# A layer with gathered experts: u rows fetched twelve rows ahead of v rows, the selection of experts in 20 parts between dot products, softmax by pairs of heads

## The chip, the cores and the metric

One core of one Trainium2 chip runs the whole program. The metric is the device time of one execution in microseconds (us). PE is TensorE (matmuls; PEld its weight loads), DVE is VectorE, ACT is ScalarE, POOL is GpSimd, SP is SyncE, which only issues DMAs.

## The reference

One layer over 256 tokens of width 2048, in float32: a short convolution and a chunked mLSTM with an output projection, then PEER (product-key retrieval), then a gate with per-layer embeddings (called PLE below), then a final RMSNorm. The change is in PEER, and touches the start of PLE:

```python
q = (xn @ wq).reshape(bsz, s, PEER_HEADS, 2, PEER_HALF)          # 8 heads
scores = jnp.einsum('bshpc,hpnc->bshpn', q, sub_keys)            # 128 keys in each half
s_top, i_top = lax.top_k(scores, PEER_TOPK)                      # 16 of 128, twice
cand_s = s_top[..., 0, :, None] + s_top[..., 1, None, :]         # 256 sums
best_s, pos = lax.top_k(cand_s, PEER_TOPK)                       # 16 of 256
idx = jnp.take_along_axis(cand_i, pos, axis=-1)                  # expert = 128 * first key + second key
gate = jax.nn.softmax(best_s, axis=-1)
a = jnp.einsum('thkd,td->thk', u_tab[idx], xt)                   # a dot product for each slot
w = jax.nn.gelu(a, approximate=False) * gt
out = jnp.einsum('thk,thkd->td', w, v_tab[idx])
```

Each token has 8 heads of 16 slots, and each slot needs one row of u_tab and one of v_tab (2048 floats each). The two tables have 16384 rows.

## The kernel before

Tokens lie on the 128 partitions, in two tiles (TT = 2). A slot of a tile is one u row and one v row for each of its 128 tokens: an indirect DMA of 128 x 8 KB = 1 MiB. There are 2 x 128 slots, so 256 u gathers and 256 v gathers, in groups of G = 4. Four buffers u_rows and four buffers v_rows, parts of the tile big, hold them.

Ahead of this stage, weights are streamed by SP through four buffers (raw and parts of big). ACT makes a high part w_hi of each (L761), POOL the rest w_lo (make_lo, L378), and PE multiplies three times. The last such product before the gathers is the query projection (blocks WQ0 to WQ0 + 3), after which scores gives the key scores of both tiles. V rows share memory with what these use, so no v row is gathered before the last scores are out; u rows may be gathered earlier.

What each engine does with the slots:

- POOL issues the gathers: gather_u a group of four at once (L386), as soon as the dot products of the group before have freed the four u buffers; gather_v one row at a time (L396), each after PE has used the v row four before it. In the loop u group g + 1 comes ahead of v group g.
- DVE computes the dot product of a u row with xn (L1257; it overwrites the u row), four in a row. It then copies the list of the next group's experts into idx_u (L1260), makes the four diagonal matrices of the group before (L1272, the tile v_diag, here parts of tmp) out of ident, act_now and gate_now, and copies idx_v (L1264).
- ACT computes Gelu of four dots (L887).
- PE adds a v row to the sums of its tile: four matmuls with the diagonal as weights (add_rows, L671). Each is recorded as two instructions, so a row is eight of them.

Selection (top_experts, L1174 to L1213) runs on DVE. The first four heads are selected two at a time while the query projection still runs. The other twelve are selected one at a time in the first twelve groups of the loop: after the dots and diagonals of a group DVE does a whole head of about 40 instructions, each step waiting for the one before. ACT copies the head's scores into scores_now first (L906). Softmax is done for four heads, and later for twelve at once (below_largest, Exp on ACT, over_sum).

Once the last query block is in, POOL issues the first v rows, makes w_lo of the first two quarters of PLE's w_gate, and goes into the loop. These two quarters were loaded before the gathers. In the second tile's rows PE transposes the first tile's normalised sums after eight rows and does its part of these two quarters after another eight.

What the loops say in DVE's order, in short:

```python
dot_products(0, par, i * 2 + (par + 2))
diagonals(1 - par, i * 2 + (par + 1))
v_list(par, i * 2 + (par + 2))
...
top_experts(1, lambda a, e: scores_now[:, e, :],
```

## Time and profile before

| | us |
|---|---|
| median of 3 runs | 2016.65 |
| the three runs | 2014.92, 2016.65, 2017.1 |
| span of the profiled execution | 2014.4 |
| PE busy | 1682.4 (84%) |
| DVE busy | 1010.1 (50%) |
| POOL busy | 1157.7 (57%) |
| ACT busy | 337.2 (17%) |
| software-made gathers, share of 16 DMA engines | 64.7% |

The span runs from the first to the last instruction of one execution, taken by the profiler; the time of a run is measured separately and has a little more around it. Busy shares are averages over stages with different limits, so they say little here: a stage has to be read by itself.

### The profile page before, as it was taken

What the parts mean: (1) busy time and instruction counts of PE and PEld (TensorE: products, weight loads), DVE (VectorE), ACT (ScalarE), POOL (GpSimd) and SP (SyncE); (2) the same over time, 40 slices, a digit from 0 to 9 for tenths busy, and PEclk for the clock granted to TensorE, in tenths of its full rate; (3) what the DMA queues carried; (4) which work ended last, traced back from release to release, by engine and by line L of the source; (5) the groups of instructions that cost most, each with busy time, mean ns of one, the idle gap of its engine ahead of it and who ended that gap; (6) DMA issues with size and microseconds to landing.
All of it is one profiled execution on the core that took longest, in us unless ns stands there. A gap on an engine that the chain in (4) does not pass through costs nothing. (4 is left out here: it accounts for less than half of the span.)

```text
span 2014.4 us, 19058 instructions
## 1 busy us (share of the span) xinstructions
PE 1682.4 (84%) x6271; PEld 1030.1 (51%) x6271; DVE 1010.1 (50%) x1767; ACT 337.2 (17%) x474; POOL 1157.7 (57%) x735
## 2 busy tenths in 40 slices
PE   7999999898975777777878787887888887878798
PEld 6988899787962332333333333343333333333376
DVE  3011410702688888875555555655464645455312
ACT  4334533343430000000000000100000000000144
POOL 4878688685775444445454545455555554555175
PEclk9999999998998888889888888999888898989899
DMA  7545455463568999999999999999999999999752
GB/s 268 179 156 188 131 192 178 148 213 133 173 243 358 396 390 382 372 394 423 422 422 422 422 422 422 422 421 421 422 422 422 422 422 422 422 422 422 282 208 84
DMA packets 133580, 658.92 MB, mean 327 GB/s; under 512 B 12300, under 2 KB 12580, under 8 KB 66980
## 3 DMA queue, kind: packets, MB, share of 16 engines
q0 software_dynamic: 73728, 536.90, 64.7%
q1 hardware_dynamic: 59668, 120.94, 17.8%
q8 instruction: 28, 0.46, 0.1%
q10 hardware_dynamic: 144, 0.52, 0.1%
q14 instruction: 12, 0.10, 0.0%
HBM read 656.23 MB, written 2.10 MB: 327 GB/s over the span
## 5 line engine op out<-in xcount | busy, mean ns | idle before, releaser
L671 PE MATMUL ps<-big,tmp 128*128 128x512 f32 x2048 | 1014.5, 659 | 278.3 <-DVE tmp L1272 278.3
L671 PEld LDWEIGHTS ps<-big,tmp 128*128 128x128 f32 x2048 | 428.7, 213 | 862.9 <-issue 533.9
L1257 DVE CUSTOM_DVE_ANT_0 big<-big,xn 128x2048 f32<-128x2048 f32 x256 | 597.8, 2346 | 451.1 <-DMA big<-in_peer_u,idx_u 444.5
L396 POOL DMA_INDIRECT big<-in_peer_v,idx_v x256 | 412.3, 1610 | 467.9 <-PE ps L671 439.9
L386 POOL DMA_INDIRECT big<-in_peer_u,idx_u x256 | 241.5, 944 | 177.8 <-DVE dots L1257 62.4
L378 POOL TENSOR_TENSOR w_lo<-big,w_hi 128x1024 fp32r<-128x1024 f32 x104 | 253.2, 2441 | 128.3 <-ACT w_hi L761 128.2
L378 POOL TENSOR_TENSOR w_lo<-raw,w_hi 128x1024 fp32r<-128x1024 f32 x104 | 249.0, 2403 | 65.2 <-ACT w_hi L761 65.1
L462 PE MATMUL ps<-xT_hi,w_lo 128*128 128x256 f32 x896 | 256.5, 286 | 5.8 <-DVE xT_lo L976 2.7
L466 PE MATMUL ps<-xT_hi,w_hi 128*128 128x256 f32 x896 | 255.4, 285 | 0.0
L464 PE MATMUL ps<-xT_lo,w_hi 128*128 128x256 f32 x896 | 255.3, 285 | 0.0
L887 ACT ACTIVATE act_now<-dots 128x4 f32<-128x4 f32 x64 | 13.1, 205 | 1083.7 <-DVE dots L1257 1083.7
L462 PEld LDWEIGHTS ps<-xT_hi,w_lo 128*128 128x128 f32 x896 | 173.9, 194 | 6.9 <-DVE xT_lo L976 2.9
L464 PEld LDWEIGHTS ps<-xT_lo,w_hi 128*128 128x128 f32 x896 | 174.0, 194 | 0.0
L466 PEld LDWEIGHTS ps<-xT_hi,w_hi 128*128 128x128 f32 x896 | 173.8, 194 | 0.0
L475 PE MATMUL ps<-w_hi,xT_lo 128*128 128x512 f32 x384 | 153.5, 400 | 6.1 <-DVE xT_lo L1156 3.9
L479 PE MATMUL ps<-w_hi,xT_hi 128*128 128x512 f32 x384 | 150.6, 392 | 0.0
L477 PE MATMUL ps<-w_lo,xT_hi 128*128 128x512 f32 x384 | 150.5, 392 | 0.0
L761 ACT ACTIVATE w_hi<-big 128x1024 fp32r<-128x1024 f32 x104 | 109.7, 1059 | 177.5 <-PE ps L466 95.7
L761 ACT ACTIVATE w_hi<-raw 128x1024 fp32r<-128x1024 f32 x104 | 109.5, 1059 | 173.7 <-PE ps L466 94.5
L1272 DVE TENSOR_SCALAR tmp<-ident,act_now,gate_now 128x128 f32<-128x128 f32 x256 | 71.9, 356 | 25.8 <-PE ps L671 13.8
L475 PEld LDWEIGHTS ps<-w_hi,xT_lo 128*128 128x128 f32 x384 | 72.9, 190 | 23.0 <-issue 5.3
L477 PEld LDWEIGHTS ps<-w_lo,xT_hi 128*128 128x128 f32 x384 | 73.0, 190 | 16.5 <-issue 1.4
(190 smaller groups left out, 721.1 us busy)
## 6 DMA issues: line engine op xcount, KB each, us to landing
raw<-in_w_in SPq DMA_DIRECT2D x28, 1024.0 KB, 5.1
big<-in_w_in SPq DMA_DIRECT2D x28, 1024.0 KB, 5.1
raw<-in_w_out SPq DMA_DIRECT2D x8, 1024.0 KB, 5.0
big<-in_w_out SPq DMA_DIRECT2D x8, 1024.0 KB, 5.0
raw<-in_peer_wq SPq DMA_DIRECT2D x8, 1024.0 KB, 5.1
big<-in_peer_wq SPq DMA_DIRECT2D x8, 1024.0 KB, 5.1
raw<-in_ple_w_gate SPq DMA_DIRECT2D x8, 1024.0 KB, 6.3
big<-in_ple_w_gate SPq DMA_DIRECT2D x8, 1024.0 KB, 5.0
```

The costliest lines, as they stand in the source:

```text
L378: pool.tensor_tensor(w_lo[buffer][:, :, :], raw[slot][:, part * KH:(part + 1) * KH, :], w_hi[buffer][:, :, :].bitcast(F32), ALU.subtract). ...
L386: pool.indirect_dma_start(out=u_rows[s], out_offset=None, in_=u_tab[:, :], in_offset=bass.IndirectOffsetOnAxis(ap=idx_u[par][:, s:s + 1], ...
L396: pool.indirect_dma_start(out=v_rows[s], out_offset=None, in_=v_tab[:, :], in_offset=bass.IndirectOffsetOnAxis(ap=idx_v[par][:, s:s + 1], ...
L462: nc.tensor.matmul(out_c, lo[:, k, c * P:(c + 1) * P], xT_hi[:, kk, :], start=(kk == 0 and c % 2 == 0), stop=False)
L464: nc.tensor.matmul(out_c, hi[:, k, c * P:(c + 1) * P], xT_lo[:, kk, :], start=False, stop=False)
L466: last = nc.tensor.matmul(out_c, hi[:, k, c * P:(c + 1) * P], xT_hi[:, kk, :], start=False, stop=(kk == KT - 1 and c % 2 == 1))
L475: nc.tensor.matmul(ps[2 * b + t][:, :], xT_lo[:, kk, t * P:(t + 1) * P], hi[:, k, :], start=(j == 0 and k == 0), stop=False)
L477: nc.tensor.matmul(ps[2 * b + t][:, :], xT_hi[:, kk, t * P:(t + 1) * P], lo[:, k, :], start=False, stop=False)
L479: last = nc.tensor.matmul(ps[2 * b + t][:, :], xT_hi[:, kk, t * P:(t + 1) * P], hi[:, k, :], start=False, stop=(j == HALVES * RING - 1 and ...
L671: last_mm = nc.tensor.matmul(ps[4 * t + n][:, :], v_diag[s], v_rows[s][:, n * NB:(n + 1) * NB], start=False, stop=True, skip_group_check=True)
L761: nc.scalar.activation(w_hi[(HALVES * slot + part) % SPLIT][:, :, :], raw[slot][:, part * KH:(part + 1) * KH, :], ACT.Copy).then_inc(hi_re ...
L1257: v.tensor_tensor_reduce(out=u_rows[s], in0=u_rows[s], in1=xn[:, t, :], scale=1.0, scalar=0.0, op0=ALU.mult, op1=ALU.add, accum_out=dots[p ...
```

## The change

The order of the gathers: POOL first gathers twelve u rows, some of them between the last make_lo of the query projection. Then, row by row, it issues v row k and u row k + 12. The gathers take their lists straight from the tile expert, so that idx_u and idx_v are gone. All these loops are written out, row by row, on POOL, DVE and ACT; PE keeps its loops.

DVE does eight dot products ahead, then for each row k the dot product of row k + 8, the diagonal of row k, and one part of a selection. Heads are selected in pairs, all eight pairs the same way; the first two still before the gathers. A pair is divided into 20 parts (best_scores, best_keys, best_sums, best_places and the rest of choose), and one row in 21 has none, so the six other pairs take rows 0 to 125. There is no scores_now and no copy into it. The diagonals lie in tiles that were in use only earlier, so tmp serves selection alone.

Softmax goes by pairs: DVE gives the negative of the largest value (neg_top), ACT does Exp with it as bias for each of two heads and sums in the same instruction (exp_gates), and DVE takes the reciprocal and multiplies (over_sum).

PLE's first two quarters: loaded only when 96 v rows are used and six pairs chosen, behind the gain row ple_rows; their w_hi on ACT and w_lo on POOL come at rows 139 to 158, and no longer ahead of the loop. PE transposes the first tile after 16 rows of the second and does its part of these quarters after 32.

```diff
--- before.py
+++ after.py
@@ -52,11 +52,22 @@
 KH = KQ // 2
 HALVES = 2
 SPLIT = 4
-EARLY = 4
-UNITS = TT * PH - EARLY
-UNIT_STEPS = 29
+SLOTS_ALL = TT * SLOTS
+PAIR = 2
+PAIRS = TT * PH // PAIR
+PAIR_SLOTS = PAIR * TOPK
+PARTS = 20
+U_AHEAD = 12
+PLE_EARLY = (150, 158)
+DOTS_AHEAD = 8
 Q_AT, B_AT, GATES_AT = 3072, 0, 7168
 BLOCKS_OUT, BLOCKS_WQ, BLOCKS_PLE = 4, 4, 4
+
+
+def choosing(k):
+
+    pair, part = 2 + k // (PARTS + 1), k % (PARTS + 1)
+    return (pair, part) if pair < PAIRS and part < PARTS else (None, None)
 
 
 class Count:
...
-        v_diag = [tmp[:, i * P:(i + 1) * P] for i in range(G)]
-        below_top = tmp[:, 512:512 + UNITS * TOPK]
...
+        v_diag = [tri, last_row, mask[:, :], ones[:, :]]
+        dots = sb("dots", [P, SLOTS_ALL])
+        stack = dots[0:TAPS * CT, 0:P]
...
-        expert = sb("expert", [P, TT * SLOTS + 2 * G], U32)
+        expert = sb("expert", [P, TT * SLOTS], U32)
+        neg_top = sb("neg_top", [P, TT * PH])
         gate = sb("gate", [P, TT * SLOTS])
         gate_sum = sb("gate_sum", [P, TT * PH])
         gate_inv = sb("gate_inv", [P, TT * PH])
-        idx_u = [sb(f"idx_u{i}", [P, G], U32) for i in range(2)]
-        idx_v = [sb(f"idx_v{i}", [P, G], U32) for i in range(2)]
-        gate_now = [sb(f"gate_now{i}", [P, G]) for i in range(2)]
-        dots = [sb(f"dots{i}", [P, G]) for i in range(2)]
-        act_now = [sb(f"act_now{i}", [P, G]) for i in range(2)]
+        act_out = scores0[:, 0, 0:2, :].rearrange("p a n -> p (a n)")
...
+            sp.wait_ge(chosen, 6)
+            sp.wait_ge(v_used, G + 96)
+            sp.dma_start(ple_rows, g_ple.to_broadcast([P, D])).then_inc(gain_in[2], 16)
             for j in range(2):
                 load(j, PLE0 * RING + j, w_gate, j, 0)
-            sp.wait_ge(now_used, UNITS + 1)
-            sp.dma_start(ple_rows, g_ple.to_broadcast([P, D])).then_inc(gain_in[2], 16)
...
-            def gather_u(par, g):
-                pool.wait_ge(idx_u_ready, g + 1)
-                pool.wait_ge(u_used, g * G + G)
+            def gather_u(k):
+
+                if k % PAIR_SLOTS == 0:
+                    pool.wait_ge(chosen, k // PAIR_SLOTS + 1)
+                pool.wait_ge(u_used, k + 1)
                 pool.sem_inc(passed_p, 1)
-                for s in range(G):
-                    pool.indirect_dma_start(
-                        out=u_rows[s], out_offset=None, in_=u_tab[:, :],
-                        in_offset=bass.IndirectOffsetOnAxis(ap=idx_u[par][:, s:s + 1], axis=0),
-                    ).then_inc(u_in[s], 16)
-
-            def gather_v(par, g):
-                pool.wait_ge(idx_v_ready, g + 1)
-                for s in range(G):
-                    pool.wait_ge(v_used, g * G + (s + 1))
-                    pool.sem_inc(passed_p, 1)
-                    pool.indirect_dma_start(
-                        out=v_rows[s], out_offset=None, in_=v_tab[:, :],
-                        in_offset=bass.IndirectOffsetOnAxis(ap=idx_v[par][:, s:s + 1], axis=0),
-                    ).then_inc(v_in[s], 16)
-
-            with pool.Fori(0, PLE0 - 1) as i:
+                pool.indirect_dma_start(
+                    out=u_rows[k % G], out_offset=None, in_=u_tab[:, :],
+                    in_offset=bass.IndirectOffsetOnAxis(ap=expert[:, k:k + 1], axis=0),
+                ).then_inc(u_in[k % G], 16)
+
+            def gather_v(k):
+
+                pool.wait_ge(v_used, k + 1)
+                pool.sem_inc(passed_p, 1)
+                pool.indirect_dma_start(
+                    out=v_rows[k % G], out_offset=None, in_=v_tab[:, :],
+                    in_offset=bass.IndirectOffsetOnAxis(ap=expert[:, k:k + 1], axis=0),
+                ).then_inc(v_in[k % G], 16)
+
+            with pool.Fori(0, PLE0 - 2) as i:
                 for j in range(RING):
                     make_lo(i * RING + j, j)
-            gather_u(0, 0)
             for j in range(RING):
+                make_lo((PLE0 - 2) * RING + j, j)
+            for k in range(0, 4):
+                gather_u(k)
+            for j in range(RING - 1):
                 make_lo((PLE0 - 1) * RING + j, j)
-            gather_u(1, 1)
+            for k in range(4, 6):
+                gather_u(k)
+            make_lo((PLE0 - 1) * RING + 3, 3)
+            for k in range(6, U_AHEAD):
+                gather_u(k)
             pool.wait_ge(lo_ready, HALVES * RING * (PLE0 + 1))
-            gather_v(0, 0)
-            for j in range(2):
-                make_lo(PLE0 * RING + j, j)
-            with pool.Fori(1, TT * GROUPS // 2) as i:
-                for par in range(2):
-                    gather_u(par, i * 2 + par)
-                    gather_v(1 - par, i * 2 + (par - 1))
-            gather_v(1, TT * GROUPS - 1)
+            for k in range(SLOTS_ALL):
+                gather_v(k)
+                if k + U_AHEAD < SLOTS_ALL:
+                    gather_u(k + U_AHEAD)
+                if k in PLE_EARLY:
+                    make_lo(PLE0 * RING + PLE_EARLY.index(k), PLE_EARLY.index(k))
...
-                    add_rows(1, GROUPS // 2, GROUPS // 2 + 1)
+                    add_rows(1, GROUPS // 2, GROUPS // 2 + 2)
                     transpose_norm(2, (0,))
-                    add_rows(1, GROUPS // 2 + 1, GROUPS // 2 + 2)
+                    add_rows(1, GROUPS // 2 + 2, GROUPS // 2 + 4)
                     pe.wait_ge(xT_v, 2 * 8 + 4)
                     for j in range(SPLIT):
                         wait_half(0, PLE0, j)
                         token_half(0, 0, j, j // HALVES)
-                    add_rows(1, GROUPS // 2 + 2, GROUPS)
+                    add_rows(1, GROUPS // 2 + 4, GROUPS)
...
+            def exp_gates(b):
+
+                act.wait_ge(top_ready, b + 1)
+                for a in range(PAIR):
+                    head, per_head = b * PAIR + a, slice((b * PAIR + a) * TOPK, (b * PAIR + a + 1) * TOPK)
+                    last = nc.scalar.activation(gate[:, per_head], gate[:, per_head], ACT.Exp,
+                                                bias=neg_top[:, head:head + 1],
+                                                accum_out=gate_sum[:, head:head + 1])
+                last.then_inc(gate_exp, 1)
...
-                hi_quarters(at_m + (1 if m else 0), at_m + RING)
+                hi_quarters(at_m + (1 if m else 0), at_m + RING - (2 if m == BLOCKS_WQ - 1 else 0))
...
-                if m == 2:
-                    gates_of(0, EARLY)
...
+            def group(g):
+
+                act.wait_ge(u_used, G + (g + 1) * G)
+                mine = slice(g * G, (g + 1) * G)
+                nc.scalar.activation(act_out[:, mine], dots[:, mine], ACT.Gelu).then_inc(act_ready, 1)
...
+            exp_gates(0)
+            exp_gates(1)
+            group(0)
+            group(1)
+            for k in range(SLOTS_ALL):
+                pair, part = choosing(k)
+                if part == 15:
+                    exp_gates(pair)
+                if k % G == G - 1 and k + DOTS_AHEAD < SLOTS_ALL:
+                    group((k + DOTS_AHEAD) // G)
+                if k == SLOTS + 7:
+                    sums_squared(0)
+                if k == SLOTS + 11:
+                    hi_quarters(PLE0 * RING, PLE0 * RING + 1)
+                if k == SLOTS + 15:
+                    transposes_hi(2, range(4))
+                if k == SLOTS + 19:
+                    hi_quarters(PLE0 * RING + 1, PLE0 * RING + 2)
...
+            wide = [P, PAIR, TOPK, TOPK]
+            cand = tmp[:, 0:PAIR * CAND].rearrange("p (h c) -> p h c", h=PAIR)
+            hot = tmp[:, PAIR * CAND:2 * PAIR * CAND].rearrange("p (h k a) -> p h k a", h=PAIR, k=TOPK)
...
+            def best_scores(pair, half):
+
+                for a in range(PAIR):
+                    for e in range(2):
+                        step.done(v.max(top_s[:, a, e, half], scores_of(pair, a, e)))
...
+            def choose(pair, part):
+
+                to = slice(pair * PAIR_SLOTS, (pair + 1) * PAIR_SLOTS)
+                e = (part - 13) // 3
+                if part == 0:
+                    step.wait()
+                    best_scores(pair, first)
...
+                elif part == 11:
+                    step.wait_apart(passed_v)
+                    step.done(v.tensor_scalar(pos_a[:, :, :], pos[:, :, :], 4, None, ALU.logical_shift_right))
+                    step.done(v.tensor_scalar(pos_b[:, :, :], pos[:, :, :], TOPK - 1, None, ALU.bitwise_and))
+                    step.done(v.tensor_copy(gate[:, to], best[:, :, :].rearrange("p h k -> p (h k)")))
+                    v.tensor_scalar(neg_top[:, pair * PAIR:(pair + 1) * PAIR], best[:, :, 0], -1.0, None, ALU.mult)\
+                        .then_inc(top_ready, 1)
...
+                elif part == 19:
                     step.wait()
...
+                    v.scalar_tensor_tensor(out=expert[:, to], in0=sel[0][:, :, :].rearrange("p h k -> p (h k)"),
+                                           scalar=float(NK), in1=sel[1][:, :, :].rearrange("p h k -> p (h k)"),
+                                           op0=ALU.mult, op1=ALU.add).then_inc(chosen, 1)
...
+                dve.wait_ge(gate_exp, pair + pairs)
+                step.done(v.reciprocal(gate_inv[:, heads], gate_sum[:, heads]))
...
+            def dot_product(k):
+
+                dve.wait_ge(u_in[k % G], k // G * 16 + 16)
+                v.tensor_tensor_reduce(out=u_rows[k % G], in0=u_rows[k % G], in1=xn[:, k // SLOTS, :], scale=1.0,
+                                       scalar=0.0, op0=ALU.mult, op1=ALU.add,
+                                       accum_out=dots[:, k:k + 1]).then_inc(u_used, 1)
+
+            def diagonal(k):
+
+                if k % G == 0:
+                    dve.wait_ge(act_ready, k // G + 1)
+                if k % PAIR_SLOTS == 0:
+                    step.wait()
+                dve.wait_ge(v_used, k + 1)
+                v.tensor_scalar(v_diag[k % G], ident[:, :], act_out[:, k:k + 1], gate[:, k:k + 1],
+                                ALU.mult, ALU.mult).then_inc(diag_ready, 1)
...
+            for pair in range(2):
+                dve.wait_ge(scores_out, 2 + (pair + 1))
...
+                for part in range(PARTS):
+                    choose(pair, part)
+            for k in range(DOTS_AHEAD):
+                dot_product(k)
+            over_sum(0, 2)
+            dve.wait_ge(scores_out, 2 + BLOCKS_WQ)
+            for k in range(SLOTS_ALL):
+                if k + DOTS_AHEAD < SLOTS_ALL:
+                    dot_product(k + DOTS_AHEAD)
+                diagonal(k)
+                pair, part = choosing(k)
+                if pair is not None:
+                    choose(pair, part)
+                    if part == PARTS - 1:
+                        over_sum(pair, 1)
+                if SLOTS + 4 <= k < SLOTS + 8:
+                    n = k - SLOTS - 4
+                    if n == 0:
+                        dve.wait_ge(v_used, G + SLOTS)
+                    v.tensor_copy(h[:, 0, n * NB:(n + 1) * NB], ps[n][:, :]).then_inc(peer_out, 1)
+                if k == SLOTS + 11:
+                    dve.wait_ge(peer_out, 4)
+                    normalise(2, (0,))
+                if SLOTS + 20 <= k < SLOTS + 24:
+                    transposes_lo(2, (k - SLOTS - 20,))
+            dve.wait_ge(v_used, G + SLOTS_ALL)
```

## Rows read from the trace of the kernel before

**Rows 1.** The page: 40 slices of 50.4 us, GB/s that the DMA engines moved.

```profile
GB/s 268 179 156 188 131 192 178 148 213 133 173 243 358 396 390 382 372 394 423 422 422 422 422 422 422 422 421 421 422 422 422 422 422 422 422 422 422 282 208 84
```

**Rows 2.** Windows: length; busy (count) of PE, PEld, DVE, ACT, POOL; clock; DMA share; GB/s.

```profile
575.00:589.00 14.00, 9.64 (x64) 8.94 (x64) 13.12 (x13) 6.46 (x8) 8.22 (x3) 0.88 0.00 1
589.00:607.00 18.00, 5.34 (x23) 2.88 (x21) 11.75 (x7) 2.57 (x4) 15.85 (x10) 0.82 0.96 386
607.00:620.00 13.00, 5.17 (x9) 2.41 (x10) 8.52 (x9) 0.62 (x2) 8.78 (x7) 0.59 0.52 200
620.00:640.00 20.00, 17.80 (x42) 7.67 (x41) 15.97 (x41) 0.20 (x1) 11.86 (x9) 1.00 1.00 406
640.00:900.00 260.00, 185.71 (x371) 78.52 (x370) 226.47 (x615) 9.97 (x26) 114.08 (x93) 0.86 0.97 388
...
930.00:1850.00 920.00, 744.43 (x1521) 317.55 (x1522) 501.34 (x712) 27.34 (x70) 477.82 (x370) 0.88 1.01 422
```

**Rows 3.** Timeline of DVE, one group with a head: start, length, instruction.

```profile
644.42 2.29 DVE L1257 CUSTOM_DVE_ANT_0 big<-big,xn 128x2048 f32<-128x2048 f32 x1 [0.38 <-DVE expert L1213]
...
653.71 1.11 DVE L1272 TENSOR_SCALAR tmp<-ident,act_now,gate_now 128x128 f32<-128x128 f32 x4 [0.20 <-ACT act_now L887]
...
666.60 2.29 DVE L1257 CUSTOM_DVE_ANT_0 big<-big,xn 128x2048 f32<-128x2048 f32 x1 [0.82 <-DVE expert L1213]
```

**Rows 4.** Timeline of DVE at the start of the gathers.

```profile
576.42 4.43 DVE L1257 CUSTOM_DVE_ANT_0 big<-big,xn 128x2048 f32<-128x2048 f32 x1
...
602.15 12.02 DVE L1257 CUSTOM_DVE_ANT_0 big<-big,xn 128x2048 f32<-128x2048 f32 x1 [0.19 <-DMA big<-in_peer_u,idx_u]
```

**Rows 5.** Timeline of POOL at the start of the gathers.

```profile
575.61 7.47 POOL L378 TENSOR_TENSOR w_lo<-big,w_hi 128x1024 fp32r<-128x1024 f32 x2 [6.84 <-ACT w_hi L761]
588.25 0.95 POOL L386 DMA_INDIRECT big<-in_peer_u,idx_u  x1 [5.17 <-issue]
...
602.79 9.22 POOL L378 TENSOR_TENSOR w_lo<-raw,w_hi 128x1024 fp32r<-128x1024 f32 x4
```

**Rows 6.** By tile, the gathers of u and of v: ns min/median/max, issue to landing.

```profile
L386 POOL DMA_INDIRECT big<-in_peer_u,idx_u x256: 934/941/1092, 549.7 to 1853.3; - x128
...
DMA to landing us min/median/max: 5.4/10.5/13.6
...
L396 POOL DMA_INDIRECT big<-in_peer_v,idx_v x256: 932/1186/3040, 593.2 to 1885.9; - x128
```

**Rows 7.** Timeline at the end of the gathers, DVE and PE.

```profile
1866.33 2.29 DVE L1257 CUSTOM_DVE_ANT_0 big<-big,xn 128x2048 f32<-128x2048 f32 x1 [0.18 <-DMA big<-in_peer_u,idx_u]
...
1898.85 2.48 DVE L1285 COPY h<-ps 128x512 f32<-128x512 f32 x4 [13.39 <-PE ps L671]
...
1869.38 29.43 PE L671 MATMUL ps<-big,tmp 128*128 128x512 f32 x64 [4.18 <-DVE tmp L1272]
```

**Rows 8.** Timeline of SP: loads of PLE's first two quarters.

```profile
559.44 5.09 SPq L320 DMA_DIRECT2D raw<-in_ple_w_gate  x2
```

**Rows 9.** Timeline of PE, two groups of four rows, with idle time before.

```profile
1291.89 16.50 PE L671 MATMUL ps<-big,tmp 128*128 128x512 f32 x32 [5.92 <-DVE tmp L1272]
...
1311.78 13.97 PE L671 MATMUL ps<-big,tmp 128*128 128x512 f32 x32 [1.65 <-DVE tmp L1272]
```

**Rows 10.** The page: Gelu on ACT with idle time before it; instruction packets, MB.

```profile
q8 instruction: 28, 0.46, 0.1%
...
L887 ACT ACTIVATE act_now<-dots 128x4 f32<-128x4 f32 x64 | 13.1, 205 | 1083.7 <-DVE dots L1257 1083.7
```

**Rows 11.** Timeline of a dot and a gather at full rate.

```profile
1520.97 2.29 DVE L1257 CUSTOM_DVE_ANT_0 big<-big,xn 128x2048 f32<-128x2048 f32 x1 [8.38 <-DMA big<-in_peer_u,idx_u]
...
1521.23 2.85 POOL L396 DMA_INDIRECT big<-in_peer_v,idx_v  x1 [2.49 <-PE ps L671]
```

**Rows 12.** Windows on PE's clock, columns as in rows 2.

```profile
1312.00:1325.00 13.00, 13.00 (x31) 5.75 (x31) 5.54 (x10) 1.30 (x3) 7.64 (x7) 1.00 1.01 419
1292.00:1296.00 4.00, 4.00 (x5) 1.72 (x6) 0.59 (x4) 0.00 (x0) 3.09 (x4) 0.50 1.01 420
```

241 lines of the change are left out of this document (78 added, 163 removed).

## The prediction, made before the changed kernel ran

> **What bounds the kernel now.** I read the page first. Its slices show three stretches: some 600 us of streamed weights, a long one near 420 GB/s, and a last one of streamed weights [rows 1]. The change lies in the long one, where 256 u rows and 256 v rows are gathered (a row here is one slot of all 128 tokens, 1 MiB).
>
> Then the windows over that stretch, for where the transfers do not run at full rate [rows 2]. From 930 on they move 422 GB/s with a DMA share of 1.01 while PE, DVE and POOL are each partly idle: transfers are the limit, and one MiB takes 1.0486 MB / 422 GB/s = 2.485 us, a u and a v row together 4.97 us. Before 900 the rate is lower. What is lost there, as window x (1 - rate/422): 18 x 36/422 = 1.5 us; 13 x 222/422 = 6.8; 20 x 16/422 = 0.8; 260 x 34/422 = 20.9. Together **30.0 us** in which the transfers had nothing to do.
>
> The timeline says why. While heads are selected, DVE does four dot products, four diagonals and a whole head in a row: from one group's first dot (644.42) to the next's (666.60) are 22.2 us, where the transfers need 4 x 4.97 = 19.9 [rows 3]. DVE is the bound there, 12 groups of about 2 us each. The 6.8 us are another wait: POOL makes four w_lo parts of the PLE gate in a row (602.79, 9.22 us), the fourth dot beside it takes 12.02 us instead of 2.29, and the next u rows can be asked for only after it [rows 4, 5].
>
> As a test of the reading: from 589, when the second u group is asked for, to the last u row, before moves 252 u, 248 v and one gain row: 501 x 2.485 = 1245.0. 589 + 1245.0 + 30.0 + 2.0 (the shortest landing, 5.4 us, less transfer and 0.94 us of issue) = 1866.0; the last dot starts at 1866.33 [rows 5, 6, 7]. So this sum can be used for the change.
>
> **The change, part by part.**
>
> *Selection in parts.* Work stays: one head takes at most 666.60 - 654.82 = 11.8 us with its waits (from the end of the diagonals to the next dot), so a pair at most 23.6; over 21 rows that is at most 1.12 us per row. With a dot (2.29) and a diagonal (1.11/4 = 0.28) DVE has at most 3.7 us to do in the 4.97 us of a row [rows 3]. DVE no longer bounds, and the 20.9 + 0.8 us should go. A pair is done after 20 rows and its slots last 32, so the lists run ahead. The waits between parts are inside the 11.8 us and now fall behind a dot.
>
> *PLE's first two w_gate quarters moved.* Their loads ran at 559, ahead of a window where DMA moved 1 GB/s, so for nothing [rows 2, 8]; now they sit among the gathers: +2 transfers, 5.0 us. Their four w_lo parts (9.22 us together, up to 7.5 a pair beside dots) move to rows 150 and 158, two at a time. What covers them: rows land 10.5 us after issue in the median, about four transfers queued [rows 5, 6]. Cost 0; without the cover up to 2 x 7.5 = 15. The hole of 6.8 us goes. PE does the same transposes and tile-0 halves, eight rows later.
>
> *Order of the gathers.* POOL now alternates v row k and u row k+12. In one turn of four buffers, 19.9 us, a v buffer needs landing 5.4 + PE 13.97/4 = 3.5 + an issue up to 2 us late = 11; a u buffer 5.4 + 2.3 + 2 = 10 [rows 3, 6, 9]. Some 9 us are left, so the queue stays filled. The diagonal of row k waits for dot k+8, whose row was asked for seven transfers before v row k: hidden. Gelu, the Exp of a pair and its table swaps have ACT's 1083.7 us of idle time [rows 10], and dots run four rows (20 us) ahead of the diagonal that needs them: 0. Softmax by pairs drops one reduction on DVE and saves nothing on the path.
>
> *The start.* POOL waits for dots 0 and 1 (u rows 4, 5) before the last quarter's w_lo. Dot 1 starts at 576.42 [rows 4]; gathers issued beside dots are held (below), so rows 4 and 5 leave POOL by 579.4 and 581.6, and two w_lo parts beside dots (7.47 us, rows 5) end near 589.1 instead of 583.1. Row 6 is transferred from about 591. PE's last query block ends 6 us later, and v row 0, behind u rows 10 and 11 which wait for dots 6 and 7, is asked for near 601.5; six queued u rows cover the transfers until 591 + 15 = 606. So full rate from **591** (bounds 584, if nothing is held, to 600, if v row 0 misses the cover).
>
> *Transfers before the last u row.* 250 u + 244 v + 3 others = 497 instead of 501: 591 + 497 x 2.485 + 2.0 = **1828.0** instead of 1866.3.
>
> *The end.* Twelve v rows are left instead of eight. Before: 1866.3 to 1898.8, 32.5 us with Gelu and a cold PE [rows 7]. Now v row 244 lands 2.5 us after the last u row, and PE does twelve rows at 3.49: 2.5 + 41.9 = **44.4**, so PE ends at 1872.4. The rest, 2014.4 - 1898.8 = 115.6 us, is unchanged.
>
> *A lock between DVE and POOL.* A gather issued 0.26 us into a dot takes 2.85 us instead of 0.94 and ends after the dot; in the same stretch u gathers, issued beside diagonals, keep 0.94 (largest of 256: 1.09) [rows 6, 11]. With one held gather and one free, plus 0.3 us between issues, POOL has 2.85 + 0.94 + 0.6 = 4.4 us per row, under 4.97. If both are held it is the bound (rival B). Taken: one held, being what a row with one dot shows. On this the Trainium skill, SBUF — State Buffer, "Who interferes with whom", says that a VectorE instruction in a two-port mode holds a port pair shared with GpSimd for its whole length, and that one with two SBUF inputs blocks a GpSimd instruction that reads SBUF. The held gather agrees, with 2.85 us. By that rule the copies, casts and scalar operations now strewn between dots would hold gathers too, which gives the time of rival B.
>
> **Sum.** 1872.4 + 115.6 = 1988.0 of span against 2014.4: -26.4. As differences: -30.0 idle, -9.9 four transfers less, +2 start, +11.9 end = -26.0; I take **-26**. The profiled execution's span of 2014.4 is 2.25 us under the median 2016.65 (runs 2014.92 to 2017.1, within what surrounds the span and one run's scatter), so the prediction is 2016.65 - 26 = **1990.5**.
>
> **Rivals.**
> A, the forecast: transfers at 422 GB/s from about 591 to the last u row. For it: that is what they do for 920 us once DVE has room. 1990.5; own range 1983 to 1998 from the bounds of the start (-7, +9) and up to 15 of w_lo cover half lost. Chance 0.74.
> B, slower than before: POOL becomes the bound while parts run. If a part of up to 1.1 us also holds the row's other gather, POOL needs 2.85 + 0.94 + 1.1 + 0.6 = 5.5 us per row; 0.5 x 120 rows = 60 us, so 2050; it decides from 4.97 us per row, and loses the whole gain at 26/120 = 0.22 us above it. Against: u gathers beside 0.28 us diagonals and the selection keep 0.94. Chance 0.06.
> C, code loading: the loops are written out 256 times on DVE and POOL. Before, 28 instruction packets served the whole kernel [rows 10]; if POOL waits for six more through the filled queue, at the longest landing of 13.6 less the 9 us to spare, 6 x 4.6 = 28, it would end near 2018; nearer the median landing, 6 x 1.5 = 9, 2000. For: nothing written out at such length runs under full transfers before. Against: few packets. Chance 0.08 (most of it near 2000 to 2010).
> D, only the selection's loss returns: the start opens a new hole (v row 0 late) and the cover at rows 150 to 158 fails; full rate only from 600 (+9) and some of the 15 us at those rows, taken as 2: 1990.5 + 11 = 2001.5. Chance 0.08.
> E, no effect: DVE still paces the rows. It would need 4.97 us per row against 3.7 at most: 2016. Chance 0.04.
> PE's clock belongs to none: after 1.65 us of idle time it is granted 1.00, 2.4 GHz, and four rows take 13.97 us; after 5.92 us it starts at 0.50, 1.2 GHz, and they take 16.5 [rows 9, 12]. The gaps will be 4.97 - 3.49 = 1.5 us per row. Were it to fall, a row at 1.2 GHz would take 7.0, PE would have no gaps, and the rows show it rising again after some 4 us of such work.
>
> **Numbers.** Faster by over 0.2% (4 us, about what runs 2 us apart can tell): A, D and nearly all of C, 0.90. Within: E and a little of C, 0.04. Slower: B, 0.06. The range 1981 to 2005 takes in A with D and the mild half of C, about 0.85.
>
> **What the next profile would show.** No window under 418 GB/s from 595 to about 1825; dots no longer in fours, one about every 5 us, with parts between; last u dot near 1828, last add_rows matmul near 1872, then 115.6 us as before; POOL's gathers of both kinds mixed between 0.94 and 2.9 us; landing above 10.5 us. Wrong would be: gathers at 2.9 us in both kinds (B), idle POOL with nothing to wait for and more instruction packets (C), a window below 400 near 600 or near row 150 (D).

## The result, and the profile after

| | before | after |
|---|---|---|
| median, us | 2016.08 (4 runs) | 2002.92 (4 runs, 2001.32 to 2005.84) |
| ratio, 95% interval | | 0.9937 [0.9925, 0.9949] |
| span of the profiled execution | 2014.4 | 1999.6 |

The change saves 13.2 us, where 26 were forecast. First the page: the slices of [rows 1] and the instruction packets of [rows 10].

```profile
GB/s 273 187 162 185 135 190 169 153 206 138 172 210 403 421 421 422 421 422 422 422 421 422 418 422 422 422 422 406 400 423 422 421 422 422 422 422 380 275 204 84
...
q8 instruction: 28, 0.46, 0.1%
...
q14 instruction: 27, 0.22, 0.0%
```

The slices that stood at 358 to 396 are at 403 to 422; two that stood at 421 and 422 have become worse, 406 and 400. The second queue of instruction packets, q14, carries 27 packets; before it carried 12. The windows of [rows 2], cut finer where the rate drops:

```profile
575.00:589.00 14.00, 7.37 (x47) 7.38 (x48) 11.87 (x8) 0.00 (x0) 13.47 (x5) 0.63 0.40 150
589.00:607.00 18.00, 6.15 (x28) 3.49 (x26) 12.13 (x25) 6.42 (x16) 9.91 (x7) 0.88 0.93 356
607.00:620.00 13.00, 9.25 (x15) 4.04 (x16) 10.75 (x30) 0.20 (x1) 10.79 (x8) 0.64 0.97 383
620.00:640.00 20.00, 14.98 (x34) 5.75 (x32) 13.32 (x25) 0.21 (x1) 9.81 (x9) 1.00 1.02 425
640.00:900.00 260.00, 191.38 (x416) 74.55 (x415) 165.72 (x305) 12.44 (x31) 102.05 (x104) 1.00 1.01 421
930.00:1355.00 425.00, 316.56 (x691) 124.85 (x689) 257.36 (x431) 25.12 (x58) 166.70 (x166) 0.99 1.01 421
1355.00:1367.00 12.00, 8.18 (x19) 3.17 (x18) 10.19 (x9) 0.20 (x1) 9.97 (x6) 1.00 1.00 411
1367.00:1379.00 12.00, 9.37 (x22) 3.73 (x21) 6.75 (x9) 0.00 (x0) 10.17 (x7) 1.00 0.97 363
...
1391.00:1403.00 12.00, 8.71 (x19) 3.55 (x20) 7.16 (x7) 0.00 (x0) 9.58 (x7) 1.00 1.01 422
1403.00:1415.00 12.00, 8.48 (x20) 3.41 (x19) 7.58 (x10) 0.20 (x1) 9.96 (x7) 1.00 1.01 420
...
1433.00:1445.00 12.00, 9.82 (x23) 4.01 (x22) 5.49 (x7) 0.20 (x1) 9.87 (x8) 1.00 0.91 334
1463.00:1841.00 378.00, 281.68 (x608) 109.71 (x607) 193.04 (x226) 3.70 (x18) 146.42 (x149) 1.00 1.01 421
```

Of the selection's loss (388 GB/s from 640 to 900) nothing is left. Idle transfers by the same sum as before, window x (1 - rate/422): 2.8 + 1.2 us from 589 to 620, and 0.3 + 1.7 + 2.5 = **4.5 us** in two holes (stretches below the full rate) at rows 150 to 164. A row of DVE answers [rows 3]: dots stand 4.98 us apart, a part follows the diagonal, and DVE then waits for DMA.

```profile
699.31 2.29 DVE L1300 CUSTOM_DVE_ANT_0 big<-big,xn 128x2048 f32<-128x2048 f32 x1 [2.42 <-DMA big<-in_peer_u,expert]
...
701.78 0.86 DVE L1195 MAX8 top_s<-scores 128x8 f32<-128x128 f32 x4
704.29 2.29 DVE L1300 CUSTOM_DVE_ANT_0 big<-big,xn 128x2048 f32<-128x2048 f32 x1 [1.64 <-DMA big<-in_peer_u,expert]
```

The gathers by tile ([rows 6]), u first: both keep a median under 1 us.

```profile
L390 POOL DMA_INDIRECT big<-in_peer_u,expert x256: 934/941/3037, 546.1 to 1823.7; - x128
L399 POOL DMA_INDIRECT big<-in_peer_v,expert x256: 937/988/2930, 603.1 to 1871.2; - x128
...
DMA to landing us min/median/max: 5.3/15.8/24.0
```

The end ([rows 7]), DVE and then PE: last dot, copy, last v row.

```profile
1840.09 2.29 DVE L1300 CUSTOM_DVE_ANT_0 big<-big,xn 128x2048 f32<-128x2048 f32 x1 [2.38 <-DMA big<-in_peer_u,expert]
...
1884.17 2.48 DVE L1346 COPY h<-ps 128x512 f32<-128x512 f32 x4 [13.38 <-PE ps L678]
```
```profile
1880.54 3.60 PE L678 MATMUL ps<-big,ones 128*128 128x512 f32 x8
```

From the last dot to the copy 44.1 us pass (forecast 44.4), from there to the end 115.4 (forecast 115.6). The last dot was forecast at 1828.0 and comes at 1840.1. So **12.1 us** are missed before the last u row, in three places, and the stretch behind it, some 0.4 us shorter than forecast, leaves 11.6 of them in the span (1999.6 for 1988.0).

*The start.* DVE and then POOL ([rows 4, 5]):

```profile
551.60 13.89 DVE L1260 TENSOR_SCALAR pos_a<-pos 128x32 uint32<-128x32 uint32 x1
...
570.45 2.29 DVE L1300 CUSTOM_DVE_ANT_0 big<-big,xn 128x2048 f32<-128x2048 f32 x1
```
```profile
551.28 9.47 POOL L381 TENSOR_TENSOR w_lo<-raw,w_hi 128x1024 fp32r<-128x1024 f32 x4
560.72 4.73 POOL L381 TENSOR_TENSOR w_lo<-big,w_hi 128x1024 fp32r<-128x1024 f32 x2
573.55 2.22 POOL L390 DMA_INDIRECT big<-in_peer_u,expert  x1 [8.10 <-DVE dots L1300]
...
578.00 7.97 POOL L381 TENSOR_TENSOR w_lo<-big,w_hi 128x1024 fp32r<-128x1024 f32 x2
586.11 2.83 POOL L390 DMA_INDIRECT big<-in_peer_u,expert  x1
...
603.13 2.93 POOL L399 DMA_INDIRECT big<-in_peer_v,expert  x1 [0.31 <-issue]
```

A DVE instruction on 32 numbers a partition takes 13.89 us, as long as POOL's six subtractions beside it. Then POOL waits 8.10 us for the first dot, and v row 0 leaves at 603.1 (forecast 601.5). At 620 the DMA packets have moved 16.64 rows, 1.03 less than the forecast's (620 - 591)/2.485 + 6: **2.6 us**.

*Rows 150 to 164.* POOL at rows 150, 158 and 165, and on DVE the dot beside row 150:

```profile
1357.54 0.94 POOL L390 DMA_INDIRECT big<-in_peer_u,expert  x1 [0.30 <-issue]
1358.49 4.64 POOL L381 TENSOR_TENSOR w_lo<-raw,w_hi 128x1024 fp32r<-128x1024 f32 x2
1363.30 2.83 POOL L399 DMA_INDIRECT big<-in_peer_v,expert  x1 [0.16 <-issue]
1366.43 2.74 POOL L390 DMA_INDIRECT big<-in_peer_u,expert  x1 [0.31 <-issue]
1369.48 2.62 POOL L399 DMA_INDIRECT big<-in_peer_v,expert  x1 [0.30 <-issue]
...
1398.47 4.64 POOL L381 TENSOR_TENSOR w_lo<-raw,w_hi 128x1024 fp32r<-128x1024 f32 x2
...
1431.01 2.66 POOL L399 DMA_INDIRECT big<-in_peer_v,expert  x1 [6.69 <-PE ps L678]
```
```profile
1359.09 6.21 DVE L1300 CUSTOM_DVE_ANT_0 big<-big,xn 128x2048 f32<-128x2048 f32 x1 [1.81 <-DMA big<-in_peer_u,expert]
```

Behind 4.64 us of subtractions POOL catches up, and each of its next three gathers falls beside a dot and is held: two subtractions and three gathers take 13.6 us (1358.49 to 1372.10), nearly three rows of 4.97, in which six gathers are due. The first hole follows, 0.3 + 1.7 us. The same 4.64 us at row 158 leave none: 422 and 420 GB/s from 1391 to 1415. The second hole, 2.5 us, has another cause: from 1420.7 to 1426.6 PE does its four tile products on the two quarters in one piece, and POOL waits 6.69 us for PE before it can issue the next v row, at 1431.0.

*Lateness.* The last dot starts 5.4 us after the transfers had moved all the bytes asked for up to its row; 2.0 was assumed for issue and landing. This lateness, the start of a row's dot less the time by which so many rows' packets (144 each) had ended, is counted from the trace's DMA packets. It starts at 1.5 and rises in eight steps of 0.6 to 1.0 us, each some 5 us behind a packet of q14, near 740, 840, 935, 1030, 1139, 1229, 1590 and 1790. One near 1409 falls among the holes, where no step can be told; other packets, most of them 160 us apart as POOL would need them, make none. Each gather also reports 16 completions, and at six of the eight steps only the last of them moves: behind the packet at 839.4 the first fifteen of row 58 follow those of row 57 after 4.97 us, the last after 5.96. So one share in sixteen of each row falls behind while the 16 DMA engines are busy on the mean all the time. Over the two holes the lateness falls by 2.7 us.

| us late at row | 20 | 100 | 150 | 200 | 255 |
|---|---|---|---|---|---|
| after | 1.5 | 4.7 | 6.5 | 3.6 | 5.4 |
| after: last of 16 completions behind the 15th | 0.4 | 3.7 | 4.2 | 3.0 | 3.8 |
| before: last of 16 completions behind the 15th | 0.2 | 0.0 | 0.4 | 0.3 | 0.3 |

Sum: 2.6 + 4.5 + 3.4 = 10.5 of the 12.1; the rest is a rate between 421 and 422.

### The profile page after: what moved, and what is told of

It reads as the page before. It is cut to its first block, busy times and chain, and to the rows that moved or that the text cites. A ratio compares the mean times of both kernels' runs of the same rounds, so it can differ in the third digit from the quotient of the medians.

```text
span 1999.6 us, 17549 instructions
## 1 busy us (share of the span) xinstructions
PE 1617.8 (81%) x6271; PEld 974.8 (49%) x6271; DVE 960.3 (48%) x1503; ACT 338.9 (17%) x493; POOL 1039.0 (52%) x734
## 4 chain that ended last, share of the span: by engine, by line
DMA 41%; PE 38%; DVE 10%; issue 7%; POOL 2%; ACT 1%; DVEq 0%; POOLq 0%
DMA big<-in_peer_u,expert 39%; PE ps L678 11%; DVE big L1300 5%; PE ps L469 4%; PE ps L473 4%; PE ps L471 4%; PE ps L482 4%; PE ps L486 4%; PE ps L484 4%; DMA big<-in_peer_v,expert 3%; POOL big L399 1%; DVE pos_a L1260 1%; PE ps L708 1%; POOL big L390 1%; DVE big L1155 0%
## 5 line engine op out<-in xcount | busy, mean ns | idle before, releaser
L678 PE MATMUL ps<-big,mix_consts 128*128 128x512 f32 x1024 | 476.8, 610 | 166.9 <-DVE mix_consts L1311 65.1
L399 POOL DMA_INDIRECT big<-in_peer_v,expert x256 | 268.5, 1049 | 659.9 <-PE ps L678 638.1
L678 PEld LDWEIGHTS ps<-big,mix_consts 128*128 128x128 f32 x1024 | 187.2, 192 | 454.8 <-issue 223.0
L390 POOL DMA_INDIRECT big<-in_peer_u,expert x256 | 266.0, 1039 | 100.3 <-issue 85.1
L678 PE MATMUL ps<-big,mask 128*128 128x512 f32 x512 | 237.8, 608 | 80.9 <-DVE mix_consts L1311 67.0
L678 PE MATMUL ps<-big,ones 128*128 128x512 f32 x512 | 237.8, 607 | 77.8 <-DVE mask L1311 73.2
L899 ACT ACTIVATE scores<-dots 128x4 f32<-128x4 f32 x64 | 13.2, 206 | 1165.5 <-DVE dots L1300 1165.5
L678 PEld LDWEIGHTS ps<-big,mask 128*128 128x128 f32 x512 | 92.9, 191 | 225.2 <-DVE mix_consts L1311 130.3
L678 PEld LDWEIGHTS ps<-big,ones 128*128 128x128 f32 x512 | 92.9, 191 | 222.0 <-DVE mask L1311 126.0
```

The source lines that it names most:

```text
L390: pool.indirect_dma_start(out=u_rows[k % G], out_offset=None, in_=u_tab[:, :], in_offset=bass.IndirectOffsetOnAxis(ap=expert[:, k:k + 1], ...
L399: pool.indirect_dma_start(out=v_rows[k % G], out_offset=None, in_=v_tab[:, :], in_offset=bass.IndirectOffsetOnAxis(ap=expert[:, k:k + 1], ...
L678: last_mm = nc.tensor.matmul(ps[4 * t + n][:, :], v_diag[s], v_rows[s][:, n * NB:(n + 1) * NB], start=False, stop=True, skip_group_check=True)
```

## The experiments

Each kernel is the changed one with one edit. All medians, in us; the kernel before measured between 2015.5 and 2016.4 beside them. The intervals of the ratios, taken together with that of after, are some 3.5 us to either side, so a smaller difference to after is not clear of noise; what is read from a trace is one execution.

| kernel | median | against after (2002.92) |
|---|---|---|
| a pair's 20 parts in one row | 2041.76 | +38.8 |
| all w_lo before u rows 4 to 11 | 2000.05 | -2.9 |
| second pair among the rows | 1998.38 | -4.5 |
| early w_lo spread on POOL | 2004.60 | +1.7 |
| early w_lo on DVE | 2003.75 | +0.8 |
| PLE's loads back ahead of the gathers | 1998.99 | -3.9 |
| 2048 counter increments on DVE | 2018.71 | +15.8 |
| DVE's late rows in a loop | 1999.75 | -3.2 |
| eight rows ahead | 2000.89 | -2.0 |
| parts together | 1991.76 | -11.2 |
| and PLE loaded early | 1986.59 | -16.3 |
| and the four single v rows apart | 1983.04 | -19.9 |

**Is it the division?**

```diff
-                    choose(pair, part)
+                    if part == 0:
+                        for each in range(PARTS):
+                            choose(pair, each)
```

> All 20 parts of a pair are done in one row, at the row where part 0 stood; Exp and the scaling stay at their rows, and nothing else changes. If the division into parts is what lets the gathers run at full rate, then a pair, some 17 us of DVE work in one piece (two heads at most 23.6 us by rows 3 of before), stands against buffers that cover about 9 us: 7 to 10 us of idle transfers at each of six pairs, 40 to 60 us more than the changed kernel's 2002.9, so 2043 to 2063, with six holes at rows 0, 21, 42, 63, 84 and 105. If it is the order of the gathers alone (twelve u rows ahead), the lump is covered and the time stays within 5 us of 2002.9.

Measured 2041.76, just under the expected 2043 to 2063; ratio to before 1.0134 [1.0119, 1.0150]. The second of the six lumps in the windows:

```profile
700.00:720.00 20.00, 14.78 (x32) 5.75 (x32) 12.44 (x40) 0.21 (x1) 7.79 (x9) 1.00 1.01 422
720.00:740.00 20.00, 14.78 (x32) 5.75 (x32) 18.73 (x46) 0.20 (x1) 5.11 (x3) 1.00 0.74 293
```

20 x (1 - 293/422) = 6.1 us at one pair; 38.8/6 = 6.5. The new order alone, with whole pairs in one piece, is slower than before: the division is what saves the selection's loss.

**The start: POOL's order.**

```diff
-            for j in range(RING - 1):
+            for j in range(RING):
                 make_lo((PLE0 - 1) * RING + j, j)
-            for k in range(4, 6):
-                gather_u(k)
-            make_lo((PLE0 - 1) * RING + 3, 3)
-            for k in range(6, U_AHEAD):
+            for k in range(4, U_AHEAD):
                 gather_u(k)
```

> POOL makes all w_lo of the last query quarter before it asks for u rows 4 to 11; the changed kernel asks for u rows 4 and 5 first. If the late query projection is what costs at the start, PE's last query block ends some 10 us earlier than 589.4, v row 0 is asked for near 591 instead of 603.1, the transfers run at full rate from about 579 instead of 593, and the last u row's dot comes about 8 us before 1840.1: some 8 us less in all, about 1995. Rival: the start is not what limits, since DVE's instruction that stands beside POOL's run of subtractions is held longer still (13.9 us now, 18.5 then) and with it dots 0 and 1 and u rows 4 and 5: within 2 us of 2002.9.

Measured 2000.05, 0.9921 [0.9908, 0.9935]. The last dot comes 1.6 us earlier (1838.5), not 8. The held instruction takes 13.90 us here too; but dots 4 and 5 come 7.5 us later (588.1, 591.0), eight u gathers of 1.9 to 2.9 us each follow one another, and v row 0 leaves at 602.2, 0.9 us earlier. So the rival is nearer: PE's last block wasn't what held v row 0, the u gathers ahead of it were.

**The start: dots before the second pair.**

```diff
-    pair, part = 2 + k // (PARTS + 1), k % (PARTS + 1)
+    pair, part = 1 + k // (PARTS + 1), k % (PARTS + 1)
...
-            for pair in range(2):
+            for pair in range(1):
                 dve.wait_ge(scores_out, 2 + (pair + 1))
...
+            make_lo((PLE0 - 1) * RING, 0)
+            for k in range(4, 6):
+                gather_u(k)
+            make_lo((PLE0 - 1) * RING + 1, 1)
+            for k in range(6, 8):
+                gather_u(k)
...
```

> Only the first pair of heads is selected ahead of the dots; the second goes into the rows as the others do (seven pairs, rows 0 to 146). DVE can so do dots 0 to 7 from about 556 on instead of 580 on, and POOL asks for u rows 4 to 7 between the parts of w_lo. If what limits the start is that u buffers come free late, eight to nine rows are moved by 590 instead of six, v row 0 is asked for near 592 instead of 603.1, and the last u row's dot comes about 6.6 us before 1840.1: some 1996. Rival: dots beside POOL's subtractions are held for the whole run of them as the instruction of the selection was (13.9 us), POOL waits for them, PE gets its last w_lo later and v row 0 is asked for no earlier than 603: within 2 us of 2002.9, or slower.

Measured 1998.38, 0.9914 [0.9900, 0.9927]. Dots begin at 556.6, 8.0 rows are moved by 590, v row 0 leaves at 597.0, and 26.6 rows are moved by 640 instead of 24.75: 4.5 us won. The holes at rows 150 to 164 take 5.6 instead of 4.5 us, where the lateness is 7.6 instead of 6.5; the last dot comes at 1837.1, 3.0 us earlier. This edit moves some of POOL's gathers too, but POOL's order alone won only 1.6 us in the run above: the start was set by DVE's order more than by POOL's.

**Rows 150 to 164: spread on POOL.** PE's four tile products on these quarters are spread as well.

```diff
-PLE_EARLY = (150, 158)
+PLE_EARLY = (150, 156, 162, 168)
...
-                    add_rows(1, GROUPS // 2 + 4, GROUPS)
+                        add_rows(1, GROUPS // 2 + 4 + j, GROUPS // 2 + 5 + j if j < SPLIT - 1 else GROUPS)
```

> The w_lo of PLE's first two quarters are made one half at a time at rows 150, 156, 162 and 168 (two halves at 150 and at 158 in the changed kernel), and PE's four tile products on them come one at a time after rows 160, 168, 176 and 184 instead of four in a row. If the two holes of the changed kernel near 1371 and 1439 (1.9 and 2.5 us of idle transfers) come from these lumps, both go, and the time is 4 us less, about 1999, as far as DMA rings that have fallen behind do not take a part of it (the rings caught up 2.7 us in these holes: then 1.5 to 2 us less is left). Rival: the holes come from something else at these rows (the load of the two quarters, the transposes): they stay, and the time with them.

Measured 2004.60, 0.9949 [0.9938, 0.9961]: no gain that can be seen. The hole behind row 150 is gone (420 GB/s from 1355 to 1379), but 24 us from 1391 run at 370 and 12 from 1427 at 376: 3.0 + 1.3 us, behind the second and the third half. At the second half a wait of POOL of 2.32 us, for nothing that the profile shows, and a gather of 2.4 us stand ahead of the 2.35 us, and two gathers of 2.8 and 3.0 us behind: together they are enough.

**Rows 150 to 164: on DVE.** POOL's make_lo at these rows goes, DVE does the four halves at rows 153 to 159, and PE's products are spread as in the run before.

```diff
...
+                if k in PLE_EARLY:
+                    quarter, part = divmod(PLE_EARLY.index(k), HALVES)
+                    dve.wait_ge(hi_ready, (PLE0 * RING + quarter) * HALVES + (part + 1))
+                    v.tensor_tensor(w_lo[HALVES * quarter + part][:, :, :], raw[quarter][:, part * KH:(part + 1) * KH, :],
+                                    w_hi[HALVES * quarter + part][:, :, :].bitcast(F32), ALU.subtract).then_inc(lo_ready, 1)
```

> The four w_lo of PLE's first two quarters are made by DVE, one each after the dots of rows 153, 155, 157 and 159, and not by POOL; PE takes its four tile products on them one at a time, as in the kernel that spread them on POOL. That kernel kept 4.2 us of idle transfers, at other places. If it is POOL that makes the holes (a subtraction of 2.36 us and behind it a v and a u gather held 2.6 to 3.0 us each, some 8 us in a row of 4.97), there is none between 1355 and 1450 now: 4 us of idle transfers less, of which the lagging DMA ring keeps up to 2.7 that it now wins back in these holes, so 1.5 to 4 us less than 2002.9. Rival: the holes come from PE's four products or from the loads themselves, and stay: within 1.5 us of 2002.9.

Measured 2003.75, 0.9939 [0.9925, 0.9953]. Its windows:

```profile
1355.00:1367.00 12.00, 8.36 (x19) 3.37 (x20) 7.99 (x12) 0.21 (x1) 4.95 (x6) 1.00 1.01 423
1367.00:1379.00 12.00, 9.45 (x22) 3.82 (x21) 6.88 (x8) 0.00 (x0) 4.78 (x5) 1.00 1.01 421
1379.00:1445.00 66.00, 49.72 (x112) 19.82 (x110) 37.11 (x43) 0.62 (x3) 27.09 (x26) 1.00 1.01 421
1463.00:1841.00 378.00, 284.66 (x623) 112.42 (x621) 194.51 (x228) 3.91 (x19) 147.35 (x150) 1.00 1.01 419
```

Both holes are gone: with PE's products spread in both kernels, it was POOL that made the holes of the one before. Yet no gain in time can be seen. The lateness no longer falls by much (7.1 at row 200, 7.4 at 255, 2.0 more than after), and the last window runs at 419 instead of 421, 1.8 us. 2.0 + 1.8 of the 4.5 us are given back there; that the buffers run short there is likely, but not shown. This profiled execution also began its gathers some 4 us later (dot 4 at 585.0 instead of 580.6), ahead of anything that the edit touches, so how much the edit itself wins stays open within the noise.

**PLE's loads back ahead of the gathers.**

```diff
-PLE_EARLY = (150, 158)
+PLE_EARLY = (20, 41)
...
             stream(wq, 0, BLOCKS_WQ, WQ0)
+            for j in range(2):
+                load(j, PLE0 * RING + j, w_gate, j, 0)
...
```

> The loads of PLE's first two quarters go back to where they stood before the change, right behind the query weights, where DMA had nothing else to do; ACT makes their w_hi after the first two Gelu, POOL their w_lo two halves at a time at rows 20 and 41, which carry no part of a selection. All else is the changed kernel. If the 5.0 us which the prediction put down for two transfers more among the gathers is real, these come back, while the lumps on POOL make their holes of about 2 us each at rows 20 and 41 instead of 150 and 158: 5 us less than 2002.9, about 1998. Rival: the two loads filled holes that are there anyway (those at the lumps): then nothing comes back, within 1 us of 2002.9.

Measured 1998.99, 0.9916 [0.9903, 0.9930]: 3.9 of the 5.0 us come back. The same lump of POOL at row 20, and the windows around it:

```profile
703.66 4.64 POOL L381 TENSOR_TENSOR w_lo<-raw,w_hi 128x1024 fp32r<-128x1024 f32 x2
```
```profile
696.00:708.00 12.00, 8.54 (x19) 3.55 (x20) 7.54 (x10) 0.21 (x1) 8.17 (x6) 1.00 1.01 419
708.00:720.00 12.00, 9.46 (x22) 3.64 (x20) 11.35 (x30) 0.21 (x1) 10.32 (x7) 1.00 1.02 424
```

No hole here, nor at row 41: there the expectation of 2 us each was wrong, and it is the most telling run on the cover. At row 20 rows are about 2 us late and 4.64 us of POOL cost nothing; in the changed kernel they cost nothing at row 158 either, 4.7 us late behind the first hole, and at row 150, 6.5 us late, they open a hole. PE's four products in a row still leave one (367 GB/s from 1415 to 1439, 3.1 us), with no w_lo on POOL near them. The kernel before does the same products among its rows, in another order of gathers and with rows 1.6 us late, and has none: no slice of [rows 1] there is under 421 GB/s.

**More instructions on DVE.** The increments move no data; the output is the same.

```diff
                 diagonal(k)
+                for _ in range(8):
+                    dve.sem_inc(passed_v, 1)
```

> DVE gets eight counter increments more in each row, 2048 instructions that move no data; the output is the same. In the changed kernel the last u row's dot starts 5.4 us behind its place in the bytes moved, and that lateness grows by about 0.9 us behind each instruction packet of DVE. If the packets of instructions that DVE loads beside the gathers cause this, some 16 more of them add up to 10 to 14 us to the lateness of the last u row (less by what the holes near rows 150 to 160 give back) and to the time: 2010 to 2017. Rival: the packets are harmless and the lateness has another cause: lateness stays near 5.4 and the time within 2 us of 2002.9 (DVE has 1.5 us or more to spare in each row).

Measured 2018.71, 1.0016 [1.0006, 1.0027], just above the expected 2010 to 2017: the whole gain of the change is lost. From its page, its windows, and its dots on DVE around the packet at 801.9:

```profile
q14 instruction: 43, 0.35, 0.0%
```
```profile
930.00:1355.00 425.00, 314.47 (x681) 124.48 (x681) 255.42 (x433) 25.12 (x58) 168.71 (x165) 0.98 1.01 414
...
1463.00:1841.00 378.00, 279.99 (x598) 109.22 (x596) 190.84 (x223) 3.91 (x19) 151.20 (x149) 0.99 1.01 416
```
```profile
801.16 2.29 DVE L1300 CUSTOM_DVE_ANT_0 big<-big,xn 128x2048 f32<-128x2048 f32 x1 [1.92 <-DMA big<-in_peer_u,expert]
...
807.11 2.29 DVE L1300 CUSTOM_DVE_ANT_0 big<-big,xn 128x2048 f32<-128x2048 f32 x1 [3.40 <-DMA big<-in_peer_u,expert]
...
812.07 2.29 DVE L1300 CUSTOM_DVE_ANT_0 big<-big,xn 128x2048 f32<-128x2048 f32 x1 [1.61 <-DMA big<-in_peer_u,expert]
```

43 - 27 = 16 packets more (128 instructions each), 15.8 us: 0.99 us a packet. The increments themselves aren't in DVE's busy time, but they don't hold it up: dots away from packets stand 4.97 us apart as in after and wait for DMA (2.40 us from 1500 to 1520 in both). Behind the packet the next dot waits 3.40 us and comes after 5.95. Lateness reaches 7.9 at row 100 (after: 4.7) and is 8.0 at the last, where the last of 16 completions comes 7.5 us behind the 15th; in between it stays mostly between 6 and 9, and a packet costs idle transfers instead (425 x 8/422 + 378 x 6/422 = 13.4 us in these two windows, against 1.0 + 0.9 in the same of after).

**Fewer.** DVE's rows 160 to 255 as a loop; ACT copies the gates that these need.

```diff
...
+            with dve.Fori(LOOPED // (2 * G), (SLOTS_ALL - DOTS_AHEAD) // (2 * G)) as i:
+                for par in range(2):
+                    for s in range(G):
+                        late_row(i * 2 + par, par, s, True)
...
```

> DVE's rows 160 to 255 are a hardware loop of eight rows and no longer written out; ACT copies the gates of these rows into two small tiles (24 short copies more). If DVE's instruction packets are what puts the last u row 5.4 us behind its place in the bytes moved, the steps behind the packets near 1409, 1590 and 1790 go, three packets fewer, and the lateness of the last u row is 2.7 to 3.7: 1.7 to 2.7 us less than 2002.9. Rival: what matters is how much POOL or PE load, or something that grows with time: lateness at the last row still above 5, time within 1 us.

Measured 1999.75, 0.9925 [0.9912, 0.9939]. The steps behind 1590 and 1790 are gone (3.5 us late at row 200, 3.4 at 255); a packet near 1405 stays, as the loop begins. That is 2.0 us of lateness less, so the theory holds in both directions; the 3.2 us of time agree but are within the noise.

**Eight rows ahead.** `U_AHEAD = 8`, `DOTS_AHEAD = 4`.

> u rows are asked for eight ahead of v rows and dots run four ahead of diagonals, instead of twelve and eight. If the sum of the prediction holds, the end after the last u row is eight rows on PE instead of twelve, 44.1 - 4 x 3.43 = 30.4 us, and four more transfers lie before the last u row, 4 x 2.485 = 9.9; v row 0 is asked for some 2 us earlier since fewer held u gathers stand ahead of it: 4 to 6 us less than 2002.9, so 1997 to 1999. Rival: eight rows ahead give less cover, new holes open while parts run, and the time is 2003 or more.

Measured 2000.89, 0.9930 [0.9916, 0.9943]. The end is 30.3 us as worked out (1853.2 to 1883.55). But dots 4 to 7 now stand behind DVE's wait for all scores (598.6 instead of 580.6), 23.3 rows are moved by 640 instead of 24.75, and 3.6 us of the gain are lost at the start. The rates from 640 on are those of after (421 to 422 GB/s to 1355, then 4.7 us of holes instead of 4.5): no cover is missing.

**Together.** The second pair among the rows, dots 8 to 11 ahead of the wait for the gates, w_lo on DVE, the loop, and u rows eight ahead from row 140 on.

```diff
...
+def u_row_of(k):
+
+    if k < SHORTER:
+        return k + U_AHEAD
+    return k + U_AHEAD - G if SHORTER + G <= k < SLOTS_ALL - U_AHEAD + G else None
...
```

> Parts that measured well, together: the second pair of heads selected among the rows; DVE makes PLE's four early w_lo; DVE's rows from 160 on in a loop. New in it: u rows 0 to 3 are asked for before the last two w_lo of the block ahead; dots 8 to 11 come before the wait for the first gates; and from row 140 on u rows run eight ahead of v rows instead of twelve, dots four instead of eight (four v rows are asked for with no u row between them). Sum from the kernel with the second pair among the rows, 1998.4: start -3, the holes at rows 150 to 164 -6.1 with 2.3 kept by the ring that has not caught up and 1.8 given back by the loop, together -5.6 at best and -3.8 if the loop only holds the ring where it was; end -13.7 + 9.9 = -3.8. So 1986 to 1988. Rival: with fewer rows ahead the lagging ring (about 7 us) leaves too little cover, and holes of 2 to 3 us open at each packet of instructions: 1993 or more.

> The same, and the loads of PLE's first two quarters right behind the query weights; DVE makes their w_lo at rows 20, 41, 62 and 83, which carry no part of a selection. If two transfers among the gathers are worth 5.0 us, the time is that of the kernel without this less 5: some 1982. Rival: the early loads delay the last query block or ACT's first exponentials by as much: no difference.

Measured 1991.76, 0.9887 [0.9872, 0.9902], and 1986.59, 0.9863 [0.9848, 0.9878]. The second is as expected: 5.2 us for two transfers. The first missed by some 4 us, and neither theory had named the cause: four v rows with no u row between them, next to one another, leave 7.2 us of idle transfers, while the lateness falls from 7.5 to 1.9. The last run takes them apart:

```diff
-SHORTER = 140
+SHORTER = (100, 112, 124, 136)
...
```

> As the kernel with all parts and PLE loaded early (1986.6), but the four v rows that are asked for with no u row between them stand apart, at rows 100, 112, 124 and 136, and not next to one another from row 140. There the four left 7.2 us of idle transfers (367 GB/s in the 55 us from 1300), and in these the rows' lateness fell from 7.3 to 2.4 us. If idle transfers and lateness are two losses that add up, the hole goes and some 5 to 7 us with it: 1980 to 1982. If they are one loss, the share of one DMA engine that has fallen behind by DVE's instruction packets and that the others wait for, the hole goes but the last u row comes 7 us or more behind its place in the bytes: within 2 us of 1986.6.

Measured 1983.04, 0.9834 [0.9821, 0.9847], 33 us under the kernel before. The window from 1300 in the kernel without and with this edit:

```profile
1300.00:1355.00 55.00, 47.39 (x120) 20.35 (x118) 27.48 (x39) 2.48 (x6) 23.58 (x22) 1.00 0.92 367
```
```profile
1300.00:1355.00 55.00, 42.45 (x106) 17.79 (x105) 31.55 (x41) 2.36 (x6) 21.41 (x23) 1.00 1.01 422
```

7.2 us of idle transfers are gone there (about 1 us appears around 1280), the last row is 5.7 us late instead of 2.4, and the last dot comes 2.4 us earlier. Neither theory alone: about half of the hole was time in which the late share caught up, the other half was loss. Both kernels spend 117.5 to 117.7 us from the copy to the end instead of 115.4; why stays open.

## Why the prediction was right and where it went wrong

- **What bounds, and the selection in parts: right.** DVE paced the rows, the loss of 21.7 us is gone, and pairs chosen in one piece undo it (+38.8).
- **The end and the rest: right.** 44.1 for 44.4 and 115.4 for 115.6.
- **The count of transfers: right,** two transfers for PLE included: 5.0 us by the sum, 5.2 and 3.9 by two runs.
- **The lock between DVE and POOL: right that it doesn't bound.** u gathers average 1.04 us and v gathers 1.05, POOL has work for less than half of a row, so rival B is refuted for this kernel: copies and casts of 0.2 us between dots hold nothing that lasts. Where POOL has a backlog, gathers in a row are held (three, 2.6 to 2.8 us each, at row 150). At the start the lock works the other way: POOL's subtractions begin at 551.28, the instruction on pos_a at 551.60, and it lasts 13.89 us, until the sixth subtraction ends. The Trainium skill, SBUF — State Buffer, "Who interferes with whom", says of a VectorE instruction in a two-port mode and GpSimd that whoever issues first gets the shared ports for the whole instruction. The order here agrees; the hold lasted over six POOL instructions, not one.
- **"Full rate from 591": 2.6 us too early.** The bounds, 584 to 600, held it. What the step left out is that POOL's run of subtractions holds the selection on DVE, and with it the dots; with the dots put ahead of the second pair 4.5 us are won at the start.
- **"Cost 0" for the w_lo at rows 150 and 158: wrong at row 150, 2.0 us of idle transfers.** The price without cover (15) was given, but the cover was taken as 9 us at every row. It had shrunk by the lateness: the same lump is free at row 20 (2 us late) and at row 158 (4.7) and not at row 150 (6.5).
- **PE's "tile-0 halves, eight rows later": put at nothing, 2.5 us of idle transfers.** They stand sixteen rows later, and four in a row keep PE from freeing v buffers while the cover is short; with no w_lo of POOL near them they still leave a hole of 3.1 us.
- **"+ 2.0" for the last row's landing: wrong, 5.4.** This is where rival C belongs, but not as it was put. No wait of POOL for code is shown: it waits for nothing that the profile shows near 851, 1123, 1390 and 1656 (2.2 to 2.6 us each), but the kernel before, whose loops are short, does so too (5.1, 4.1 and 2.1 us near 886, 1152 and 1415). What cost time was DVE's code: each packet of 128 instructions puts the rows behind it about 0.9 us later, eight times that can be seen. The rival looked at who executes the written-out loop and not at whose transfers its code disturbs. The Trainium skill, Runtime: NRT & Kernel Launch, "Instruction fetch mechanics", says that the cost of crossing into a new block of instructions is mostly hidden. For DVE's own instructions that agrees: from 640 to 1840 its waits are for DMA (493.1 us) and in small part for PE and ACT. For the time it doesn't: 16 packets more cost 15.8 us.
- **Rival D** named two of the places, the start and the cover at rows 150 to 158, at 9 + 2 us; they measured 2.6 and 2.0. That its 2001.5 lies 1.4 us from the result is luck: PE's products and DVE's packets, which it did not name, make up for the start that it put too high.

The experiments' gains can't simply be added: idle transfers let the late share catch up, so closing a hole returned between nothing that can be seen (w_lo on DVE) and about half (single v rows apart) of what its window shows. Which DMA engine falls behind stays open, as the packets show no engine. So does why a packet costs it 0.9 us: in the trace the packet of 8 KB itself takes 0.31 to 0.36 us, about as long as a gather's of the same size (0.31 in the median).

## What to carry to other kernels

Where gathers run at full rate, another engine's instructions can be traffic that costs time, as DVE's were here: keep written-out loops short, or loop where nothing varies, and count instruction packets before and after. Cover isn't a constant of the buffers; compare a row's arrival with the bytes moved at the place where the cover is needed. Work that fills idle DMA time ahead of a saturated stretch belongs there, and the next stretch's first step can often begin as soon as the first part of its list is known.

## What the runs showed of the hardware

- A DVE instruction, whose neighbour of the same shape takes 0.17 us, took 13.89 us beside six POOL subtractions back to back, and 13.90 when POOL's order behind them was another.
- Of a gather's 16 completions one alone fell behind: 0.4 us after the 15th at row 20, 4.2 at row 150, and 7.5 at the last row with 16 instruction packets more.
- A subtraction of 128 x 1024 takes POOL 2.35 us and DVE 1.22 us.
- About 1 us per 128 DVE instructions when gathers are saturated: 0.99 in time, 0.9 in lateness.
- PE kept a granted clock of 1.00, 2.4 GHz, over most of the stretch with gaps of 1.27 us in each row, and took 3.69 us for a row against 3.60 at the end, where rows follow one another every 3.43 us without a gap.
